# Attention: the products whose maxima are taken become pairs of 64-row tiles, high part of the query by high part of the key

## The chip, the cores and the metric

The kernel runs on one core of one Trainium2 chip. The metric is the device time of one execution in microseconds (us), the median of several runs. The engines that the text names are TensorE (PE, with its weight loads shown apart as PEld), VectorE (DVE), ScalarE (ACT), GpSimd (POOL) and SyncE (SP), which here only issues transfers.

## The reference

The program is a two-layer block over 2048 latent and 256 context tokens. The first layer mixes tokens by attention with 12 query heads and 4 key heads of 64 dimensions (and by a Fourier transform), the second by a bidirectional mLSTM scan; each is wrapped in normalisation, modulation and projections. The change lies in the attention of the latent queries over all 2304 keys:

```python
def attend(q, k, v):
    s = jnp.einsum('bqhgd,bkhd->bhgqk', q, k, preferred_element_type=jnp.float32) * (HEAD_DIM ** -0.5)
    p = jax.nn.softmax(s, axis=-1).astype(v.dtype)
    return jnp.einsum('bhgqk,bkhd->bqhgd', p, v)
```

A softmax needs a number to subtract from each query's scores before the exponential. Any number near the row's maximum does, since it cancels in the quotient.

## The kernel before

Queries and keys are split into a high and a low part of 64 rows each. In the DRAM tensor `s_q` a head has the high part of the query in rows 0 to 63 and the low part in rows 64 to 127. In SBUF, `kres[:, g]` has the high part of key head g in rows 0 to 63 and the same high part again in rows 64 to 127; `kres[:, NKV + g]` has the low part, and a row of ones.

`attention(...)` is called twice: for the 256 context queries (tag `ac_`, `LAT` false) and for the 2048 latent ones (tag `al_`, `LAT` true). The latent call goes over 48 blocks n (12 heads by 4 groups of 512 queries). For one block TensorE does four kinds of work:

- **maximum products** (`high_scores`, line 1094): 20 products x = 0 to 19 of 128 queries by up to 512 keys. Per group of 128 queries there are five, four of 512 columns and one of 256, so x = 4, 9, 14, 19 are the narrow ones. Each goes into one of three PSUM banks `al_sx` in rotation (`slots[x % 3]`), from which VectorE takes the maximum over the keys (`maxima`, line 1017). `bias` (line 1023) makes of the 20 the negated maximum of each query, and SP puts it into a row of `al_qb`.
- **scores** (lines 1106 and 1107): for j = 0 to 8, the products of two tiles of 128 keys by 512 queries, four matmuls of 512 columns per j. They already contain the negated maximum; ScalarE takes the exponential (line 962).
- **values** (line 1116): for each j two products with 64 columns of values as weights, one for each half of the array's columns, three j at a time. They are plain float32, and each is two records in the trace. The products of the two kinds above are of type fp32r, one record each.
- **folds** (lines 1128 and 1129): once a block, into the third of the banks, after which VectorE divides (lines 1038 and 1042).

The order is written out by hand in `body`: the maximum products belong to the next block, n + 1, and stand as pairs of two successive x between this block's work. With P0 to P9 for the pairs, S0 to S8 for the scores and V for a burst of values of three j (12 records), one block is

```
V  P0 S0  P1 S1  P2 S2  P3  V  P4 S3  P5 S4  P6 S5  P7  V  P8 S6  P9 S7  folds S8
```

VectorE follows with the two maxima of each pair, in the same order; between the maxima of P3 and P4 it adds two exponentials (line 1031), between P7 and P8 one more (line 1034). POOL adds the rest.

What holds a maximum product back is the bank: product x waits until the maximum of x - 3 has been taken (`sx_max`), and in each block the third bank also for the division of an earlier block. The queries of a block come by SP in `load_x` (line 896, one transfer of 128 rows into `al_qx`), two blocks ahead, in two buffers. In the first block the 20 products stand alone, ahead of everything; the last block has no pairs beside it. So 47 blocks have the order shown.

Of the kernel before, what the change touches and what calls it, by code (L numbers as in the profile page):

```python
# [20 lines left out]
F32 = mybir.dt.float32  # L21
# [5 lines left out]
P = 128  # L27
# [8 lines left out]
HD = 64  # L36
# [788 lines left out]
def attention(nc, m, a, s, keep, kres, vres, tag, q0, nq, nb, nk):  # L825
# [3 lines left out]
    LAT = NP > 1  # L829
# [6 lines left out]
    NX = nq * NS  # L836
# [4 lines left out]
    qx = m.sb(tag + "qx", [P, QB, W], F32R) if LAT else qa  # L841
# [9 lines left out]
    slots = [m.ps(tag + f"sx{i}") for i in range(3)]  # L851
    acc = m.ps(tag + "acc")
    fo = slots[2]
    NSX = 3 if LAT else 2
    assert not LAT or (NX + 1) % NSX == 0 and NX % NSX == 2
    fold_ld, ones_done, zero_done = m.sem(tag + "fold_ld"), m.sem(tag + "ones"), m.sem(tag + "zero")
    x_ld, q_ld, row_ld = (m.sem(tag + x, QB) for x in ("x_ld", "q_ld", "row_ld"))
# [6 lines left out]
    fixed = lambda n: isinstance(n, int)  # L864
# [22 lines left out]
    with nc.Block() as block:  # L887

        @block.sync
        def _(sp):  # L890
            sp.dma_start(fold[:], a["fold"]).then_inc(fold_ld, 16)

            def load_x(n, p):
                h = n // nb
                cols = bass.ds((q0 + (n % nb) * nq) * P, W)
                sp.dma_start(qx[:, p, :].bitcast(F32), s["q"][bass.ds(h, 1), :, cols].rearrange("h p n -> p (h n)")).then_inc(x_ld[p], 16)

            def load(n, p):
                h = n // nb
                cols = bass.ds((q0 + (n % nb) * nq) * P, W)  # L900
                sp.dma_start(qa[:, p, :].bitcast(F32), s["q"][bass.ds(h, 1), :, cols].rearrange("h p n -> p (h n)")).then_inc(q_ld[p], 16)
                sp.dma_start(qb[0:HD, p, :].bitcast(F32), s["q"][bass.ds(h, 1), 0:HD, cols].rearrange("h p n -> p (h n)")).then_inc(q_ld[p], 16)

            def row(n, p):
                sp.wait_ge(negm_done, n + 1)
                if fixed(n) and n == 0:
                    sp.wait_ge(zero_done, 1)
                for i in range(nq):
                    sp.dma_start(qb[HD:HD + 1, p, i * P:(i + 1) * P].bitcast(F32), negm[:, p, i:i + 1].bitcast(F32)).then_inc(row_ld[p], 16)

            def store(n, p):
                sp.wait_ge(o_done, n + 1)
                h = n // nb
                rows = bass.ds((q0 + (n % nb) * nq) * P, W)
                sp.dma_start(s["attn"][rows, bass.ds(h * HD, HD)].rearrange("(t p) d -> p t d", p=P), o[:, p % 2]).then_inc(stored[p % 2], 16)

            for n in range(QB):
                if LAT:
                    load_x(n, n)
                load(n, n)  # L920
            row(0, 0)
            if not LAT:
                for n in range(1, TOTAL):
                    row(n, n)

            def body(g, n, p, v, nxt):
                more = LAT and not (fixed(n) and n + 2 >= TOTAL)
                if more:

                    sp.wait_ge(sx_mm, (n + 1) * NX)  # L930
                    load_x(n + 2, p)
                if LAT and nxt is not None:
                    row(n + 1, 1 - p)
                if not (fixed(n) and n == 0):
                    store(n - 1, prev_p(p, 1))
                if more:

                    sp.wait_ge(st_mm, (n + 1) * NP)
                    load(n + 2, p)

            over_blocks(sp, body)
            store(TOTAL - 1, TOTAL - 1)
            for i in range(2):
                sp.wait_ge(stored[i], 16 * (TOTAL // 2))
# [136 lines left out]
        @block.tensor  # L1081
        def _(pe):
            mm = nc.tensor.matmul

            def high_scores(n, p, v, g, x):
                if x == 0:
                    pe.wait_ge(x_ld[p], (v + 1) * 16) if LAT else pe.wait_ge(q_ld[p], 32)
                if not (fixed(n) and n == 0 and x < NSX):
                    pe.wait_ge(sx_max, n * NX + (min(x - 1, 0) if LAT and x < NSX else x + 1 - NSX))
                if LAT and x == 2 and not (fixed(n) and n < 3):  # L1090
                    pe.wait_ge(o_done, n - 2)
                lo, width = spans[x % NS]
                i = x // NS
                mm(slots[x % NSX][:, 0:width], qx[:, p, i * P:(i + 1) * P], kres[:, g, lo:lo + width], start=True, stop=True).then_inc(sx_mm, 1)  # L1094

            def scores(g, n, p, v, j):
                k = n * NP + j
                if j == 0:
                    pe.wait_ge(q_ld[p], (v + 1) * 32 if LAT else 32)
                    pe.wait_ge(row_ld[p], (v + 1) * (16 * nq) if LAT else 16 * nq)  # L1100
                if not (fixed(k) and k < 2):
                    pe.wait_ge(e_done, k - 1)
                dst = st[(NP * p + j) % 2]
                for t in range(2):
                    keys = slice((2 * j + t) * P, (2 * j + t + 1) * P)
                    mm(dst[:, t, 0:W], kres[:, g, keys], qa[:, p, :], start=True, stop=False)  # L1106
                    y = mm(dst[:, t, 0:W], kres[:, NKV + g, keys], qb[:, p, :], start=False, stop=True)  # L1107
                y.then_inc(st_mm, 1)

            def values(g, n, p, j):  # L1110
                pe.wait_ge(e_done, n * NP + j + 1)
                if j == 0 and not (fixed(n) and n == 0):

                    pe.wait_ge(ot_done, n)
                for t in range(2):
                    y = mm(acc[t * HD:(t + 1) * HD, 0:W], vres[:, 2 * j + t, g, :], e[:, pair(p, j), t, :], start=(j == 0), stop=(j == NP - 1))  # L1116
                y.then_inc(pv_mm, 1)

            def folded(n, p):
                pe.wait_ge(ot_done, n + 1)  # L1120
                pe.wait_ge(asum_done, n + 1)
                if not (fixed(n) and n == 0):
                    pe.wait_ge(o_done, n)
                if LAT:
                    pe.wait_ge(sx_max, TOTAL * NX if fixed(n) and n + 2 >= TOTAL else n * NX + (2 * NX + 18))
                for i in range(nq):
                    at, cols = i * (HD + 1), slice(i * P, (i + 1) * P)
                    mm(fo[:, at:at + HD], ot[:, p % 2, cols], fold[:, 0:HD], start=True, stop=True)
                    y = mm(fo[:, at + HD:at + HD + 1], asum[:, p % 2, cols], ones[:], start=True, stop=True)
                y.then_inc(fold_mm, 1)  # L1130

            def body(g, n, p, v, nxt):
                started = not (fixed(n) and n == 0)
                last_g = (n - 1) // NB if fixed(n) else g
                if not LAT:
                    scores(g, n, p, 0, 0)
                    if started:
                        values(last_g, n - 1, p - 1, 0)
                    if n >= 2:
                        folded(n - 2, p - 2)  # L1140
                    return
                x = 0

                def some(count):
                    nonlocal x
                    if nxt is not None:
                        for i in range(x, x + count):
                            high_scores(n + 1, 1 - p, v + p, nxt, i)
                        x += count

                for j in range(NP):
                    if j == 0 and started:
                        for i in range(NP - C, NP):
                            values(last_g, n - 1, 1 - p, i)
                    if j and j % C == 0:
                        some(EXTRA)
                        for i in range(j - C, j):
                            values(g, n, p, i)
                    some(AHEAD[j])
                    scores(g, n, p, v, j)  # L1160
                    if j == 7 and started:
                        folded(n - 1, 1 - p)

            pe.wait_ge(fold_ld, 16)
            pe.wait_ge(ones_done, 1)
            for n in range(1 if LAT else TOTAL):
                for x in range(NX):
                    high_scores(n, n, 0, n // NB, x)
            over_blocks(pe, body)
            n = TOTAL - 1  # L1170
            if LAT:
                for j in range(NP - C, NP):
                    values(NKV - 1, n, 1, j)
                folded(n, 1)
            else:
                values(NKV - 1, n, n, 0)
                folded(n - 1, n - 1)
                folded(n, n)
# [882 lines left out]
```

## Time and profile before

| | |
|---|---|
| median of 3 runs | 4188.26 us (4185.9 to 4190.44) |
| the profiled execution | 4191.84 us, of which the trace's span is 4190.2 us |
| latent attention in the trace | about 872 to 2002 us |
| mean granted TensorE clock over the span | 0.929 of full speed |

The trace of one execution gives each instruction a start, a duration, and the event that ended the idle time before it. PE records overlap: a matmul's end is modelled, and the next one starts before it. So the price of a matmul in a stream is the distance from its start to the next start, and not its duration. The first matmul after a change of shape starts in the record together with its weight load, so its own streaming begins later than its start.

### The profile page before, as it was taken

The numbers are of one execution on the slowest core, as the hardware profiler recorded it, in microseconds if no ns is written. First come the engines' busy times: TensorE is split into PE (matmuls) and PEld (weight loads), VectorE is DVE, ScalarE is ACT, GpSimd is POOL, SyncE is SP. The second block draws the span as 40 slices with busy tenths as digits, with TensorE's granted clock in tenths as the row PEclk, the third lists the DMA queues.
The fourth block names the chain that finished last, engine by engine and source line by source line (L and its number), as shares of the span: only waits on it lengthen the run. The fifth ranks groups of instructions, "written<-read, shape, count | busy, mean of one in ns | idle before, by whom it ended". The sixth has DMA issues, their size and how long they took to land. (4 is left out here: it accounts for less than half of the span.)

```text
span 4190.2 us, 51199 instructions
## 1 busy us (share of the span) xinstructions
PE 3694.5 (88%) x17280; PEld 2784.6 (66%) x17280; DVE 2302.2 (55%) x3742; ACT 1339.0 (32%) x1955; POOL 1455.7 (35%) x964
## 2 busy tenths in 40 slices
PE   7999966589999999999189699999999968988687
PEld 4788754456666666665178588888877756876575
DVE  4533239756667676765637653333344335777555
ACT  3322225324444444444110132222223223655200
POOL 1100027336777767677203311000100002333243
PEclk8999986679999999999599899999999987999898
DMA  5212128511111111110244332221111115555443
GB/s 183 93 70 69 56 97 288 158 35 31 38 32 37 37 32 38 31 38 23 91 143 179 131 108 72 70 69 68 68 46 51 34 42 167 185 192 203 162 175 115
DMA packets 278209, 393.60 MB, mean 94 GB/s; under 512 B 79612, under 2 KB 167212, under 8 KB 277888
## 3 DMA queue, kind: packets, MB, share of 16 engines
q1 hardware_dynamic: 220256, 303.64, 22.1%
q10 hardware_dynamic: 47392, 50.50, 3.9%
q0 software_dynamic: 10368, 36.97, 2.2%
q8 instruction: 112, 1.84, 0.2%
q14 instruction: 81, 0.66, 0.1%
HBM read 269.71 MB, written 121.20 MB: 93 GB/s over the span
## 5 line engine op out<-in xcount | busy, mean ns | idle before, releaser
L235 PE MATMUL pj_acc<-pj_whi,pj_h_hi 128*128 128x512 f32 x2064 | 813.4, 394 | 22.8 <-DVE pj_h_lo L481 22.8
L237 PE MATMUL pj_acc<-pj_whi,pj_h_lo 128*128 128x512 f32 x2064 | 808.6, 392 | 0.0
L236 PE MATMUL pj_acc<-pj_wlo,pj_h_hi 128*128 128x512 f32 x2064 | 808.4, 392 | 0.0
L1017 DVE TENSOR_REDUCE al_mx<-al_sx 128x1 f32<-128x512 f32 (+1 forms) x960 | 562.3, 632 | 267.3 <-PE al_sx L1094 254.1
L962 ACT ACTIVATE al_e<-al_st 128x1024 f32<-128x1024 f32 x432 | 443.1, 1026 | 577.3 <-PE al_st L1107 567.8
L481 DVE TENSOR_TENSOR pj_h_lo<-pj_hall,pj_h_hi 128x1024 fp32r<-128x1024 f32 x258 | 369.2, 1432 | 352.2 <-ACT pj_h_hi L369 352.2
L431 POOL TENSOR_TENSOR pj_wlo<-pj_wst,pj_whi 128x2048 fp32r<-128x2048 f32 x28 | 128.5, 4588 | 975.8 <-ACT pj_whi L351 975.8
L992 POOL TENSOR_TENSOR al_acc_p<-al_acc_p,al_e 128x1024 f32<-128x1024 f32 x192 | 457.5, 2383 | 19.7
L235 PEld LDWEIGHTS pj_acc<-pj_whi,pj_h_hi 128*128 128x128 f32 x2064 | 391.2, 190 | 106.5 <-DVE pj_h_lo L481 26.2
L237 PEld LDWEIGHTS pj_acc<-pj_whi,pj_h_lo 128*128 128x128 f32 x2064 | 390.6, 189 | 82.4
L236 PEld LDWEIGHTS pj_acc<-pj_wlo,pj_h_hi 128*128 128x128 f32 x2064 | 391.1, 189 | 80.8
L369 ACT ACTIVATE pj_h_hi<-pj_hall 128x1024 fp32r<-128x1024 f32 x258 | 272.5, 1056 | 524.4 <-PE pj_acc L237 508.5
L1116 PE MATMUL al_acc<-al_e,vres 128*64 128x512 f32 x1728 | 402.5, 601 | 0.0
L1106 PE MATMUL al_st<-al_qa,kres 128*128 128x512 f32 x864 | 344.4, 399 | 3.6 <-DMA al_qb<-al_negm 3.2
L1107 PE MATMUL al_st<-al_qb,kres 128*128 128x512 f32 x864 | 340.0, 394 | 0.0
L1094 PE MATMUL al_sx<-kres,al_qx 128*128 128x512 f32 (+1 forms) x960 | 298.0, 393 | 9.6 <-DMA al_qx<-s_q 7.3
L492 DVE COPY pj_stage<-pj_acc 128x512 f32<-128x512 f32 x122 | 84.4, 692 | 356.5 <-PE pj_acc L237 356.5
L1094 PEld LDWEIGHTS al_sx<-kres,al_qx 128*128 128x128 f32 x960 | 171.7, 190 | 158.3 <-issue 121.9
L988 POOL TENSOR_TENSOR al_acc_p<-al_e 128x1024 f32<-128x1024 f32 x48 | 160.4, 3341 | 305.8 <-ACT al_e L962 305.8
L1116 PEld LDWEIGHTS al_acc<-al_e,vres 128*64 128x64 f32 x1728 | 111.2, 136 | 211.2 <-issue 194.8
L235 PE MATMUL mo_acc<-ow_whi,mo_y_hi 128*128 128x512 f32 x544 | 220.2, 405 | 11.4 <-DVE mo_r L1473 11.4
L1882 PE MATMUL ml_pup<-ml_vw,ml_k 128*128 128x258 f32 x576 | 170.4, 422 | 55.0 <-DVE ml_state L1836 44.6
(256 smaller groups left out, 5554.8 us busy)
## 6 DMA issues: line engine op xcount, KB each, us to landing
s_proj<-pj_stage SPq DMA_DIRECT2D x194, 256.0 KB, 2.1
pj_wst<-in_w ACTq DMA_DIRECT2D x28, 1024.0 KB, 5.4
ml_k<-s_proj SPq DMA_DIRECT2D x36, 512.0 KB, 5.7
ml_v<-s_proj SPq DMA_DIRECT2D x36, 512.0 KB, 9.6
mo_in<-s_proj SPq DMA_DIRECT2D x34, 512.0 KB, 5.9
hm_w<-in_ada_w SPq DMA_DIRECT2D x16, 1024.0 KB, 6.6
ml_q<-s_proj SPq DMA_DIRECT2D x32, 512.0 KB, 7.7
s_h<-ml_h POOLq DMA_DIRECT2D x32, 512.0 KB, 5.7
```

The source lines that it names most:

```text
L235: nc.tensor.matmul(out, s_hi, m_hi, start=start, stop=False)
L236: nc.tensor.matmul(out, s_hi, m_lo, start=False, stop=False)
L237: return nc.tensor.matmul(out, s_lo, m_hi, start=False, stop=stop)
L369: nc.scalar.activation(h_hi[:, k % RING], hall[:, :, t, :], ACT.Copy).then_inc(hi_done, 1)
L481: V.tensor_tensor(h_lo[:, k % RING], hall[:, :, t, :], h_hi[:, k % RING].bitcast(F32), ALU.subtract).then_inc(lo_done, 1)
L962: nc.scalar.activation(e[:, pair(p, j), :, :], st[(NP * p + j) % 2][:, :, 0:W], ACT.Exp).then_inc(e_done, 1)
L992: nc.gpsimd.tensor_tensor(acc_p[:], acc_p[:], e[:, pair(p, j)], ALU.add).then_inc(add_p, 1)
L1017: V.tensor_reduce(mx[:, x:x + 1], slots[x % NSX][:, 0:spans[x % NS][1]], AX.X, ALU.max).then_inc(sx_max, 1)
L1094: mm(slots[x % NSX][:, 0:width], qx[:, p, i * P:(i + 1) * P], kres[:, g, lo:lo + width], start=True, stop=True).then_inc(sx_mm, 1)
L1106: mm(dst[:, t, 0:W], kres[:, g, keys], qa[:, p, :], start=True, stop=False)
L1107: y = mm(dst[:, t, 0:W], kres[:, NKV + g, keys], qb[:, p, :], start=False, stop=True)
L1116: y = mm(acc[t * HD:(t + 1) * HD, 0:W], vres[:, 2 * j + t, g, :], e[:, pair(p, j), t, :], start=(j == 0), stop=(j == NP - 1))
```

## The change

In the latent call alone:

- A maximum product uses 64 rows of the array in place of 128. Product x with even x takes rows 0 to 63, with odd x rows 64 to 127; the built instructions carry a tile of 64 rows by 128 columns at row 0 or row 64, where they had one of 128 by 128. The number of columns (512 or 256), the banks and the order of the instructions on TensorE stay as they are.
- So that both halves have the same data, `load_x` fills both halves of `al_qx` with the high part of the query, by two transfers of 64 rows. Computed is the maximum over the high part of the query by the high part of the key; before, the whole query by the high part of the key.
- The wait for a bank is taken once a pair, by the even product, and for what the odd one needs: x waits for the maximum of x - 2, where x waited for x - 3 and x + 1 for x - 2. The pair x = 0, 1 waits for all maxima of the block before.

```diff
@@ load_x
-                sp.dma_start(qx[:, p, :].bitcast(F32), s["q"][bass.ds(h, 1), :, cols].rearrange("h p n -> p (h n)")).then_inc(x_ld[p], 16)
+                for half in (slice(0, HD), slice(HD, P)):
+                    sp.dma_start(qx[half, p, :].bitcast(F32), s["q"][bass.ds(h, 1), 0:HD, cols].rearrange("h p n -> p (h n)")).then_inc(x_ld[p], 16)
@@ high_scores
-                    pe.wait_ge(x_ld[p], (v + 1) * 16) if LAT else pe.wait_ge(q_ld[p], 32)
-                if not (fixed(n) and n == 0 and x < NSX):
-                    pe.wait_ge(sx_max, n * NX + (min(x - 1, 0) if LAT and x < NSX else x + 1 - NSX))
+                    pe.wait_ge(x_ld[p], (v + 1) * 32) if LAT else pe.wait_ge(q_ld[p], 32)
+                last = x + 1 if LAT else x
+                if not (fixed(n) and n == 0 and last < NSX) and not (LAT and x % 2):
+                    pe.wait_ge(sx_max, n * NX + (min(last - 1, 0) if LAT and last < NSX else last + 1 - NSX))
...
-                mm(slots[x % NSX][:, 0:width], qx[:, p, i * P:(i + 1) * P], kres[:, g, lo:lo + width], start=True, stop=True).then_inc(sx_mm, 1)
+                half = slice(HD * (x % 2), HD * (x % 2) + HD) if LAT else slice(0, P)
+                mm(slots[x % NSX][:, 0:width], qx[half, p, i * P:(i + 1) * P], kres[half, g, lo:lo + width], start=True, stop=True).then_inc(sx_mm, 1)
```

## Rows read from the trace of the kernel before

**Rows 1.** Windows: the latent attention, and 100 us from its middle; busy us (instructions), clock, DMA.

```profile
872.00:2002.00 1130.00, 1115.90 (x5184) 683.86 (x5184) 757.15 (x1200) 471.91 (x480) 793.37 (x336) 0.99 0.13 33
1400.00:1500.00 100.00, 100.00 (x468) 60.94 (x468) 70.98 (x111) 42.74 (x44) 68.66 (x30) 1.00 0.13 32
```

**Rows 2.** Waits from 1100 to 1800 us: who waited for whom, us, times, longest.

```profile
DVE al_mx L1017 <- PE al_sx L1094: 157.9, 111, 3.6
...
PEld al_sx L1094 <- DVE al_mx L1017: 2.3, 12, 0.2
```

**Rows 3.** PE in order of time, 1391 to 1416 us: start, us, instruction, count.

```profile
1392.44 0.40 PE L1107 MATMUL al_st<-al_qb,kres 128*128 128x512 f32 x1
1392.77 2.79 PE L1116 MATMUL al_acc<-al_e,vres 128*64 128x512 f32 x12
1395.50 0.73 PE L1094 MATMUL al_sx<-kres,al_qx 128*128 128x512 f32 x2
1396.06 0.39 PE L1106 MATMUL al_st<-al_qa,kres 128*128 128x512 f32 x1
...
1396.99 0.62 PE L1094 MATMUL al_sx<-kres,al_qx 128*128 128x512 f32 x2
1397.45 0.39 PE L1106 MATMUL al_st<-al_qa,kres 128*128 128x512 f32 x1
...
1398.36 0.51 PE L1094 MATMUL al_sx<-kres,al_qx 128*128 128x256 f32 x2
1398.70 0.40 PE L1106 MATMUL al_st<-al_qa,kres 128*128 128x512 f32 x1
...
1399.63 0.61 PE L1094 MATMUL al_sx<-kres,al_qx 128*128 128x512 f32 x2
1400.17 2.80 PE L1116 MATMUL al_acc<-al_e,vres 128*64 128x512 f32 x12
1402.90 0.61 PE L1094 MATMUL al_sx<-kres,al_qx 128*128 128x512 f32 x2
1403.35 0.40 PE L1106 MATMUL al_st<-al_qa,kres 128*128 128x512 f32 x1
...
1407.43 2.79 PE L1116 MATMUL al_acc<-al_e,vres 128*64 128x512 f32 x12
...
1415.74 2.80 PE L1116 MATMUL al_acc<-al_e,vres 128*64 128x512 f32 x12
```

**Rows 4.** Weight loads (PEld) in order of time, same stretch; in brackets idle time before, releaser.

```profile
1393.25 0.14 PEld L1116 LDWEIGHTS al_acc<-al_e,vres 128*64 128x64 f32 x2 [0.29 <-issue]
1393.68 0.14 PEld L1116 LDWEIGHTS al_acc<-al_e,vres 128*64 128x64 f32 x2 [0.29 <-issue]
...
1395.49 0.30 PEld L1094 LDWEIGHTS al_sx<-kres,al_qx 128*128 128x128 f32 x2 [0.81 <-issue]
1395.84 0.19 PEld L1106 LDWEIGHTS al_st<-al_qa,kres 128*128 128x128 f32 x1
...
1396.76 0.42 PEld L1094 LDWEIGHTS al_sx<-kres,al_qx 128*128 128x128 f32 x2
```

**Rows 5.** Weight loads at 643 us, in the modulation products (tiles of 32 columns).

```profile
643.01 0.13 PEld L138 LDWEIGHTS hm_acc<-hm_bias,hm_sel 1*32 1x32 f32 x2 [0.17 <-issue]
643.98 0.16 PEld L140 LDWEIGHTS hm_acc<-hm_w,hm_sil 128*32 128x32 f32 x8 [0.84 <-issue]
644.43 0.09 PEld L161 LDWEIGHTS hm_prow<-hm_rows,hm_sel 128*2 128x2 f32 x1 [0.30 <-issue]
644.86 0.09 PEld L161 LDWEIGHTS hm_prow<-hm_rows,hm_sel 128*2 128x2 f32 x1 [0.34 <-issue]
```

**Rows 6.** Groups by line and shape, 1100 to 1800 us: busy us, mean ns, idle before.

```profile
L1017 DVE TENSOR_REDUCE al_mx<-al_sx 128x1 f32<-128x512 f32 x489 | 319.7, 685 | 166.8 <-PE al_sx L1094 157.9
...
L1094 PEld LDWEIGHTS al_sx<-kres,al_qx 128*128 128x128 f32 x610 | 107.4, 188 | 93.2 <-issue 73.8 <-DVE al_mx L1017 2.3
...
L1116 PEld LDWEIGHTS al_acc<-al_e,vres 128*64 128x64 f32 x1102 | 70.9, 136 | 134.5 <-issue 124.5 <-ACT al_e L962 10.0
...
L1017 DVE TENSOR_REDUCE al_mx<-al_sx 128x1 f32<-128x256 f32 x123 | 51.4, 418 | 0.0
```

**Rows 7.** DVE in order of time, 1391 to 1411 us, beside the PE rows above: maxima, addition.

```profile
1396.03 3.66 DVE L1017 TENSOR_REDUCE al_mx<-al_sx 128x1 f32<-128x512 f32 x6 [3.47 <-PE al_sx L1094]
1400.06 1.29 DVE L1017 TENSOR_REDUCE al_mx<-al_sx 128x1 f32<-128x512 f32 x2 [0.36 <-PE al_sx L1094]
1401.26 2.23 DVE L1031 TENSOR_TENSOR al_acc_d<-al_e 128x1024 f32<-128x1024 f32 x1
1403.43 1.02 DVE L1017 TENSOR_REDUCE al_mx<-al_sx 128x1 f32<-128x512 f32 x2
```

**Rows 8.** Transfers: count, KB each, us from issue to landing.

```profile
al_qx<-s_q SPq DMA_DIRECT2D x48, 256.0 KB, 2.9
```

**Rows 9.** SP's queue and PE, each in order of time, at the start of the latent attention.

```profile
868.90 0.42 SPq L896 DMA_DIRECT2D al_qx<-s_q  x1
...
872.03 11.05 PE L1094 MATMUL al_sx<-kres,al_qx 128*128 128x512 f32 x20 [7.28 <-DMA al_qx<-s_q]
```

## The prediction

> **What bounds the kernel now.** I read the windows first, then the waits, then TensorE in order of time. The windows [rows 1] show TensorE busy for 1115.9 of the 1130 us of latent attention, and for all of a 100 us stretch in its middle at a granted clock of 1.00, against 71% for VectorE and 69% for GpSimd there. The waits [rows 2] say who is late: in 700 us VectorE waits 157.9 us for maximum products, TensorE's loads for maxima only 2.3 us. So in this stage time is what TensorE's stream of matmuls takes, and the change has to be priced in starts of that stream. Since records overlap, I price by distance from start to start.
>
> **What the pairs save.** P1, two products of 512 columns, takes 1396.99 to 1397.45, 0.46 us; the four scores after it take 0.91 us to 1398.36, or 0.228 each; P2, one product of 256 and one of 512, takes 0.34 us [rows 3]. A block has six pairs of the first kind and four of the second: 6 x 0.456 + 4 x 0.342 = 4.10 us. If the two products of a pair stream side by side, a pair takes as long as its wider product, 0.228, and ten take 2.28 us. Saved: 1.82 us a block.
>
> That tiles do run side by side the modulation products show [rows 5]: L138, two records of 512 columns on one tile, takes 643.01 to 643.98, 0.97 us; L140, eight such records on four column tiles, takes 643.98 to 644.86, 0.88 us. These are column tiles; no row of this trace shows two row tiles at once.
>
> **What the pairs cost.** The order on TensorE stays, but a pair now has another shape than the scores around it. What a change of shape costs can be read at the values, which use 128 x 64 tiles among 128 x 128 ones. Their loads come 0.43 us apart, two at a time [rows 4], so the six steps of a burst stream for 2.58 us. From the last score at 1392.44 to S0 at 1396.06 [rows 3] pass 3.62 us, of which stream 0.228 (score) + 2.58 (values) + 0.456 (P0) = 3.26; 0.36 us are left. From P3 at 1399.63 to S3 at 1403.35 pass 3.72 us, of which 0.456 + 2.58 + 0.342 = 3.38 stream; 0.34 are left. Each stretch has two changes of shape, so one costs 0.17 to 0.18 us. I take 0.175.
>
> The loads say what it consists of [rows 4]. Within one shape, the load for P1 begins at 1396.76, 0.23 us before its product, under the running score. After the values, PEld is idle for 0.81 us though it waits for nothing but "issue", and loads P0's weights only at 1395.49, when the values have streamed out; P0 begins after it. A change of shape thus exposes the end of the old stream and one load.
>
> Does that hold where only the rows of the tile change? [Rows 5] has one such place: L138 is built on a tile of 32 rows, L140 on 128, both 32 columns wide, with no wait between. L140's load is not drawn ahead: it comes at 643.98 after 0.84 us of idle, when L138 is done. The next load, L161's, is again on 128 rows and 32 columns, and there the load comes early, at 644.43, halfway through L140. The price there is 0.97 - 2 x 0.43 = 0.11 us, with 32 columns to load; 64 columns more cost 136 to 188 ns, 0.052 us [rows 6], so with 128 columns it would be 0.11 + 0.08 = 0.19. That fits 0.175.
>
> The Trainium skill, TensorEngine Tiling (Array Packing), Tiling Modes, has as a key property that changing the tiling mode, and not merely the tile, drains the engine. The 0.34 to 0.36 us left over around the values agree with it, and it speaks against this change.
>
> How many changes are new? Before, each of three bursts of values has one on either side: 6 a block. Now P1, P2, P5, P6 and P9 stand between scores and have two new ones each; P0, P3, P4, P7 and P8 touch values on one side, where the change was there before, and have one new one each. New: 10 + 5 = 15 a block, 15 x 0.175 = 2.63 us.
>
> **What the new wait costs.** An even product now waits for the maximum of x - 2, and the scores queue behind it. I laid VectorE beside this from P0's record at 1395.50 as zero. Now: P0 streams 0.11 to 0.34, S0 0.51 to 1.42, P1 1.60 to 1.83, and so on with 1.49 us a step; P3 ends at 4.81, the values run 4.98 to 7.56, S3 ends at 9.05, P5 would begin at 9.23. VectorE's step of two maxima is 2 x 0.685 = 1.37 us [rows 6], below 1.49, so it keeps up as far as P3. The maxima of P3 began 0.20 us after its first product (4.36) before, at 4.56 (1400.06 in [rows 7]); now at 4.81 + 0.20 = 5.01, 0.45 later. Behind them stand the addition of 2.23 us and the maximum x = 8, for which P5 waits; it ended at 1404.45 less one narrow maximum (0.42), at 8.53, and now ends at 8.98. With 0.2 us for the signal and the load, P5 begins at 9.2 and isn't held; an addition that doesn't overlap the maxima as it does here holds it by up to 0.3. I take 0.1, with 0 and 0.4 as ends. Elsewhere the maximum asked for is done by then (x = 10 for P6, x = 12 for P7).
>
> **The rest.** The query comes in two transfers for one, with the same bytes, two blocks ahead; a block lasts 22.97 us (the values at 1392.77 to the same burst of the next block at 1415.74 [rows 3]) and a transfer lands in 2.9 us [rows 8], which hides the one more issue of 0.42 us [rows 9]. Behind it on SP stands the row of negated maxima, which itself waits for a maximum that comes most of a block later. If this cover were gone, the price would be these 0.42 us a block, 20 us in all. Only the first block has no cover: 0.4 us once. Its 20 products run at VectorE's pace (20 maxima, 12.6 us) and keep it. The score products wait for nothing new.
>
> **The sum.** -1.82 + 2.63 + 0.1 = +0.91 us a block; times 47, +43 us. On the profiled execution's 4191.84 us that is 4235; this execution lies 3.6 us above the median of 4188.26, so as a median 4231 us. The ends: a change of shape at 0.19 and a hold of 0.4 give +1.43 a block, 4255; at 0.16 with no hold, +0.58, 4215.
>
> **Rivals.**
> 1. The pair costs more than one stream. (a) The weights of the two tiles load one after the other: a load of 128 columns is 2 x 0.052 = 0.104 us longer [rows 6], ten a block, 49 us, 4280. For it: all 128 columns of both halves are loaded, where the values' pairs load 64 each. Against: the values' loads come two at once in 0.14 us [rows 4]. (b) The two don't stream side by side at all, and the change doesn't do what it says: 1.82 us a block not saved, 86 us, 4317. For it only that no row shows two row tiles at once.
> 2. Faster: the change of rows is no change of shape for the loads, and a row tile's weights are drawn ahead under the running scores. Then TensorE saves 1.82 us a block, but VectorE is the bound from P1 to P7: P7 waits for the maximum x = 12, which is 0.53 + 11 x 0.685 + 2 x 0.418 + 2.23 = 11.1 us after P0 at the earliest, with P7 itself and the signals the values begin at 11.7, against 11.93 (1407.43) now [rows 3, 6, 7]. That is 0.2 us; the last two pairs save 0.3 more. 0.5 x 47 = 24 us: 4165. Deciding is whether PEld loads a pair's weights before the score ends. Against it stands L140's load [rows 5], for it that this is one place, with another number of rows. The Trainium skill, TensorE: Matmul & The Clock Gate, Part 3, says that loads are pulled ahead of running matmuls when the row group does not conflict or the background buffer is the target, and that tiles packed in one array take one matmul's time and some 4 ns per further tile; no run here shows that for row tiles.
> 3. No change: a change of shape costs only the 0.11 us of [rows 5], 128 columns or not. 15 x 0.11 - 1.82 = -0.17 us a block, which VectorE's chain takes back: 4185 to 4190.
>
> **How the numbers follow.** What a measurement of this kernel can tell from no change is about 0.2%, 8.4 us. The forecast has 0.55 (own range 4215 to 4255), rival 1a 0.14, 1b 0.07, rival 2 0.13, rival 3 0.11. So slower 0.76, within 0.2% 0.11, faster 0.13. A range from 4178 to 4300 leaves out rival 2 (0.13) and rival 1b (0.07).
>
> **What would show it.** Right: in the new trace PEld is idle ahead of each pair and each score after it; the distance from a score to the next score across a pair is 0.55 to 0.6 us where it was 0.46; the two products of a pair start together; a block takes 23.9 us. Wrong: a pair's loads start 0.2 us ahead of it, under a score (rival 2); the pair's two starts are 0.1 or 0.23 us apart (rival 1); or TensorE's wait for maxima grows to a microsecond a block, when VectorE's chain was mis-laid.

## The result, and the profile after

The changed kernel takes 4278.57 us (median of 4 runs, 4274.14 to 4284.94) where the kernel before took 4189.35 in the same comparison: 1.0214 times as long, interval 1.0196 to 1.0232, or 89.2 us more. The forecast was 4231 us, 43 us more. The direction was right; the size was about half of what came, and the missing half has two large causes and a small one, which the profile of after shows and the experiments below take apart.

The windows of after, beside [rows 1] (columns as there):

```profile
872.00:2090.00 1218.00, 1172.47 (x5180) 584.62 (x5180) 810.12 (x1198) 471.06 (x480) 783.67 (x336) 0.99 0.12 31
1400.00:1500.00 100.00, 97.75 (x437) 48.69 (x435) 68.12 (x102) 39.56 (x42) 65.37 (x28) 1.00 0.13 32
```

The granted clock is what it was, and VectorE and GpSimd do less in 100 us than before; fewer matmuls pass in the same time, 437 records where [rows 1] has 468. TensorE was busy for all of the 100 us before; now 2.25 us are idle. The latent attention, from its first product to its last output, went from 1130 us (872.03 to 2002) to 1220 us (872.56 to 2092): 90 us longer, which is the whole difference, so nothing has to be looked for elsewhere.

TensorE in order of time, beside [rows 3]: V is a burst of values (x12), and the lines of 64 rows are pairs.

```profile
1394.65 2.80 PE L1119 MATMUL al_acc<-al_e,vres 128*64 128x512 f32 x12
...
1398.36 0.39 PE L1109 MATMUL al_st<-al_qa,kres 128*128 128x512 f32 x1
1398.59 0.39 PE L1110 MATMUL al_st<-al_qb,kres 128*128 128x512 f32 x1
1398.91 0.50 PE L1097 MATMUL al_sx<-kres,al_qx 64*128 64x512 f32 x2
1399.34 0.50 PE L1109 MATMUL al_st<-al_qa,kres 128*128 128x512 f32 x1
1399.68 0.39 PE L1110 MATMUL al_st<-al_qb,kres 128*128 128x512 f32 x1
...
1402.45 2.79 PE L1119 MATMUL al_acc<-al_e,vres 128*64 128x512 f32 x12
...
1406.42 0.39 PE L1110 MATMUL al_st<-al_qb,kres 128*128 128x512 f32 x1
1407.40 0.50 PE L1097 MATMUL al_sx<-kres,al_qx 64*128 64x512 f32 x2 [0.59 <-DVE al_mx L1018]
...
1411.67 2.80 PE L1119 MATMUL al_acc<-al_e,vres 128*64 128x512 f32 x12
1419.52 2.79 PE L1119 MATMUL al_acc<-al_e,vres 128*64 128x512 f32 x12
```

A block, from V at 1394.65 to the same burst at 1419.52, takes 24.87 us, 1.90 more than the 22.97 of [rows 3]; 1.90 x 47 = 89 us. That is nearly, but not quite, where the 89 us lie: the blocks aren't all like this one (the wait at P9 varies, and so did B before), and over the whole trace the time from the first burst to the last grew from 1093.4 to 1178.2 us, by 85. The other 5 lie ahead of the first burst (below).

I cut the block at its bursts into three stretches: A from V over P0 to P3 to the next V, B over P4 to P7, and C over P8, P9, the folds and S8. In the rows above B is 1394.65 to 1402.45 (7.80), C 1402.45 to 1411.67 (9.22), and then comes the next block's A, 1411.67 to 1419.52 (7.85). Before, A, B and C took 7.40, 7.26 and 8.31 us [rows 3] (B varies there; its mean over all blocks is 7.30).

Around one pair the price can be read. The last score starts at 1398.59, and 0.228 us is what a score takes from start to start within one shape; the pair starts at 1398.91, 0.09 us later than that. The score after the pair, at 1399.34, takes 0.34 to the next one where 0.228 is its stream: 0.11 of load. The pair, its load inside the record, takes 0.43 to that score, which is 0.11 of load, 0.228 of stream and 0.09 once more. So each change of shape costs 0.09 + 0.11 = 0.20 us, and the two products of a pair take one stream.

The loads of the same moment, beside [rows 4]:

```profile
1398.37 0.19 PEld L1110 LDWEIGHTS al_st<-al_qb,kres 128*128 128x128 f32 x1
1398.90 0.19 PEld L1097 LDWEIGHTS al_sx<-kres,al_qx 64*128 64x128 f32 x2 [0.35 <-DVE al_mx L1018]
1399.34 0.19 PEld L1109 LDWEIGHTS al_st<-al_qa,kres 128*128 128x128 f32 x1 [0.25 <-issue]
1399.44 0.19 PEld L1110 LDWEIGHTS al_st<-al_qb,kres 128*128 128x128 f32 x1
```

PEld is idle ahead of the pair (0.35) and ahead of the score after it (0.25): neither load is drawn ahead under the running stream, though the load at 1399.44, within one shape, is. The two loads of a pair are done in 0.19 us, which is what one takes. Wherever a pair follows a score and isn't held, the distance is 0.32 to 0.33 us, in this trace as in that of experiment two, so the 0.09 are the same at every place.

The waits of 700 us, beside [rows 2]:

```profile
DVE al_mx L1018 <- PE al_sx L1097: 176.9, 227, 3.6
PEld al_sx L1097 <- DVE al_mx L1018: 90.3, 199, 1.0
...
PE al_sx L1097 <- DVE al_mx L1018: 15.9, 28, 0.6
```

TensorE's loads waited 2.3 us for maxima before, and now 90.3. Most of that is no wait: the 0.35 of idle time ahead of each pair is the running stream and its end, put down to the last semaphore that came. The row to read is the third one. 28 times in 700 us, once a block, TensorE itself stands 0.57 us (15.9 / 28) before a pair. It is P9, at 1407.40 above: 0.98 us after the score ahead of it, where 0.32 is the unheld distance, so it is held for 0.66 us. VectorE and GpSimd show what P9 waits for:

```profile
1402.45 1.02 DVE L1018 TENSOR_REDUCE al_mx<-al_sx 128x1 f32<-128x256 f32 x2 [0.17 <-PE al_sx L1097]
1403.38 3.36 DVE L1035 TENSOR_TENSOR al_acc_d<-al_acc_d,al_e 128x1024 f32<-128x1024 f32 x1
1406.67 2.29 DVE L1018 TENSOR_REDUCE al_mx<-al_sx 128x1 f32<-128x512 f32 x4
```

```profile
1403.31 2.35 POOL L989 TENSOR_TENSOR al_acc_p<-al_e 128x1024 f32<-128x1024 f32 x1 [8.03 <-ACT al_e L963]
```

VectorE's second addition, between the maxima of P7 and of P8, takes 3.36 us, and P9 asks for a maximum of P8, queued behind it. The same two instructions in the kernel before (VectorE, then GpSimd):

```profile
1408.24 1.22 DVE L1034 TENSOR_TENSOR al_acc_d<-al_acc_d,al_e 128x1024 f32<-128x1024 f32 x1
```

```profile
1408.29 3.41 POOL L988 TENSOR_TENSOR al_acc_p<-al_e 128x1024 f32<-128x1024 f32 x1 [5.88 <-ACT al_e L962]
```

Before, VectorE began 0.05 us ahead of GpSimd, ran for 1.22, and GpSimd's addition took 3.41. After, GpSimd begins 0.07 us ahead, runs for 2.35, and VectorE's takes 3.36. Whoever comes second ends about when the first's time and its own are both over: 2.35 + 1.22 - 0.07 = 3.50, near the 3.36, and before 1.22 + 2.35 - 0.05 = 3.52, near the 3.41. The Trainium skill, SBUF — State Buffer, section SBUF: two separate sides, says that VectorE (with two operands in SBUF) and GpSimd take a pair of ports as a lock, for a whole instruction, and that the later one stands still; both rows agree, to 0.14 us.

The order turned in every one of the 47 blocks. Measured from the burst of values ahead of them, VectorE's addition begins 0.81 us in before and 0.93 us in after; GpSimd's begins 0.86 to 0.94 us in before and 0.77 to 0.86 after. The place of the pair P7 fits both. GpSimd waits for an exponential of S5, which stands ahead of P7, and the burst behind P7 starts 0.08 us later after that score (0.75 us after its last matmul, 0.67 before); VectorE's addition stands behind the maxima of P7, and these wait for it (0.17 in the row at 1402.45).

One piece more lies in the first block, whose 20 products stand alone. [Rows 9] has them as one run of 11.05 us; now each pair waits for the pair before it:

```profile
872.56 0.80 PE L1097 MATMUL al_sx<-kres,al_qx 64*128 64x512 f32 x2 [7.56 <-DMA al_qx<-s_q]
874.11 0.80 PE L1097 MATMUL al_sx<-kres,al_qx 64*128 64x512 f32 x2 [0.75 <-DVE al_mx L1018]
...
885.73 0.79 PE L1097 MATMUL al_sx<-kres,al_qx 64*128 64x512 f32 x2 [0.78 <-DVE al_mx L1018]
```

From the first product to the first score pass 19.3 us where it was 16.2. In the experiments below it is 19.3 to 19.9 in each kernel with the new wait and 16.2 in each without, so the wait costs 3.1 us here, once. From there to the first burst pass another 7.6 us against 5.9. The granted clock is 0.50, the 1.2 GHz level, when that stretch begins, and rises within it: before it is 0.90 over 891 to 895 us, in after it is still 0.50 there and 0.64 over 895 to 900. So the work runs at the lower level for longer. In experiment two, which has the same pairs, the clock is 0.85 over 891 to 895 us and the stretch takes 6.2, so most of this piece isn't a price of the change.

### The profile page after: what moved, and what is told of

Same layout as the page of the kernel before. It is cut to its first block and busy times, and to the rows that moved or that the text cites. A ratio compares the mean times of both kernels' runs of the same rounds, so it can differ in the third digit from the quotient of the medians.

```text
span 4279.3 us, 51022 instructions
## 1 busy us (share of the span) xinstructions
PE 3754.5 (88%) x17280; PEld 2687.9 (63%) x17280; DVE 2356.1 (55%) x3742; ACT 1338.1 (31%) x1955; POOL 1445.4 (34%) x964
## 5 line engine op out<-in xcount | busy, mean ns | idle before, releaser
L993 POOL TENSOR_TENSOR al_acc_p<-al_acc_p,al_e 128x1024 f32<-128x1024 f32 x192 | 494.7, 2577 | 19.7
L1109 PE MATMUL al_st<-al_qa,kres 128*128 128x512 f32 x864 | 386.4, 447 | 3.8 <-DMA al_qb<-al_negm 3.3
L1097 PE MATMUL al_sx<-kres,al_qx 64*128 64x512 f32 (+1 forms) x960 | 243.3, 481 | 41.5 <-DVE al_mx L1018 33.9
L1097 PEld LDWEIGHTS al_sx<-kres,al_qx 64*128 64x128 f32 x960 | 90.7, 186 | 284.0 <-DVE al_mx L1018 160.1
L989 POOL TENSOR_TENSOR al_acc_p<-al_e 128x1024 f32<-128x1024 f32 x48 | 113.1, 2356 | 405.3 <-ACT al_e L963 405.3
L1109 PEld LDWEIGHTS al_st<-al_qa,kres 128*128 128x128 f32 x864 | 162.6, 188 | 118.8 <-issue 97.8
```

The source lines that it names most:

```text
L993: nc.gpsimd.tensor_tensor(acc_p[:], acc_p[:], e[:, pair(p, j)], ALU.add).then_inc(add_p, 1)
L1097: mm(slots[x % NSX][:, 0:width], qx[half, p, i * P:(i + 1) * P], kres[half, g, lo:lo + width], start=True, stop=True).then_inc(sx_mm, 1)
```

## The experiments

Each is compared with the kernel before. My theory from here on (it leaves the first block out): (1) a change of shape costs 0.20 us and not 0.175, 15 x 0.20 - 1.82 = 1.2 us a block; (2) P9 is held by 0.66 us a block, because the order of the two additions turned round. Rivals were that the pair's joint wait holds TensorE, that the pairs don't stream side by side, and that the pairs cost something of their own (a load, a bank) beside the change of shape.

**One: each product waits for itself.** The changed kernel with the old waits:

```diff
-                last = x + 1 if LAT else x
-                if not (fixed(n) and n == 0 and last < NSX) and not (LAT and x % 2):
+                last = x
+                if not (fixed(n) and n == 0 and last < NSX):
```

> The changed kernel with each maximum product waiting for its own bank again (x for the maximum of x - 3), the shapes and the loads of the change kept. Theory A: the 0.66 us for which P9 is held in each block come from VectorE's second addition (1.2 us before, 3.3 us now, because GpSimd has the memory port first); product 19 must wait for the maximum of 16 in any case, so the time stays, 4270 to 4285 us. Rival: the earlier wait of the even product is what costs; then the hold goes, 47 x 0.66 = 31 us, about 4248 us.

Measured 4277.6 us, ratio 1.0208 (1.0188 to 1.0228), beside the 1.0214 of the changed kernel. TensorE at P9:

```profile
1406.21 0.49 PE L1097 MATMUL al_sx<-kres,al_qx 64*128 64x512 f32 x1
1406.88 0.38 PE L1097 MATMUL al_sx<-kres,al_qx 64*128 64x256 f32 x1 [0.17 <-DVE al_mx L1018]
1407.19 0.50 PE L1109 MATMUL al_st<-al_qa,kres 128*128 128x512 f32 x1
```

The even product goes at once, the odd one stands 0.67 us behind it, and the scores stand behind the odd one. The joint wait is not the cause of the hold at P9; what is late is VectorE.

**Two: VectorE's addition first.** The changed kernel; GpSimd's first addition waits for VectorE's second one:

```diff
+                pool.wait_ge(add_d, n * 2 + 2)
```

> The changed kernel with one wait more on GpSimd: its first addition of a block waits until VectorE's second addition is done. Theory A: that addition takes 1.2 us again, the maxima of P8 follow at once, P9 is not held, 47 x 0.66 = 31 us less: 4243 to 4255 us; GpSimd starts 1.2 us later, which it has room for. Rival (the hold comes from the pair's wait, or the addition is off the path): 4270 to 4285 us, or more if GpSimd's later start holds the exponentials.

Measured 4254.31 us, 1.0154 (1.0136 to 1.0172), 62.9 us over before where the changed kernel has 89.2. VectorE's second addition by line and shape (count, busy us, mean ns), 1100 to 1800 us, first of the changed kernel, then of this one:

```profile
L1035 DVE TENSOR_TENSOR al_acc_d<-al_acc_d,al_e 128x1024 f32<-128x1024 f32 x28 | 93.4, 3335 | 0.0
```

```profile
L1036 DVE TENSOR_TENSOR al_acc_d<-al_acc_d,al_e 128x1024 f32<-128x1024 f32 x29 | 35.2, 1216 | 0.0
```

and the waits for maxima in the same stretch, of which TensorE's own row is gone:

```profile
PEld al_sx L1098 <- DVE al_mx L1019: 73.9, 203, 0.4
```

C is 8.55 us where it was 9.22, A and B are 7.84 and 7.81 as in the changed kernel. So the hold costs 24 to 26 us by the times. By the traces it is 29: from the first burst to the last pass 1149.1 us here and 1178.2 in the changed kernel. The two profiled executions themselves lie 28 us apart (4280.96 and 4252.84), so the medians' 24 to 26 differ from the traces by what one run differs from the next. What is left, 24.20 us a block against 22.97, gives the price of a change of shape once more: (1.23 + 1.82) / 15 = 0.203 us; over all blocks, (1149.1 - 1093.4) / 47 = 1.19 us, it is 0.200. The 73.9 us of the loads' "wait" stand although nothing is held, which shows what that row was.

**Three: GpSimd's addition first, in the kernel before.** The hold alone, with the old products:

```diff
+                    dve.wait_ge(add_p, n * 5 + 1)
```

> The kernel before with the opposite order forced: VectorE's second addition waits until GpSimd's first addition of the block is done; 128-row products and their waits as before. Theory A: the addition ends 2.4 us later, the maximum of 16 with it, and product 19 is held by some 0.8 us a block in the kernel before too: 4215 to 4235 us. Rival: who goes first doesn't matter to TensorE, 4185 to 4195 us.

Measured 4228.4 us, 1.0096 (1.0076 to 1.0115): +37 us without any pair. C takes 9.17 us where it took 8.31, and TensorE's wait is the same one as in the changed kernel:

```profile
PE al_sx L1095 <- DVE al_mx L1017: 17.4, 29, 0.6
```

So the order of two additions, in a kernel that differs in nothing but the wait that turns it, is worth 37 us, where the whole change was forecast at 43. Here the addition doesn't lose a race: it is made to wait until GpSimd's is done and then takes 1.23 us, and it ends 4.56 us after its burst began, where it ends 4.29 after in the changed kernel. That may be why the hold costs more here; it wasn't tested, and that P9 comes later in the changed kernel, by the pairs ahead of it, may add to it.

**Four: both products on one half.** The changed kernel with rows 0 to 63 for either product of a pair. Everything else, the shape changes included, is as in the changed kernel:

```diff
-                half = slice(HD * (x % 2), HD * (x % 2) + HD) if LAT else slice(0, P)
+                half = slice(0, HD) if LAT else slice(0, P)
```

> The changed kernel with both products of a pair on the same tile (rows 0 to 63), so that they have 64 rows and the changes of shape but can't stream side by side. If the pairs of the change do stream side by side, this takes back the 1.82 us a block: 4278.6 + 86, less up to 14 us by which a slower stream eases the hold of P9: 4345 to 4365 us. Rival: row tiles never ran side by side and the change's cost is that; then it stays at 4275 to 4285 us.

Measured 4358.98 us, 1.0403 (1.038 to 1.0426), 80 us over the changed kernel, where 1.82 us a block would be 86. Where nothing is held, the count comes out: A and B take 8.51 and 8.64 us, 1.49 more than in the changed kernel, where the streams of P0 to P7 make 1.48. C stays at 9.2, since its slower pairs wait less at P9 (about 0.3 us in place of 0.66). Loads and matmuls of P1 (first PEld, then PE):

```profile
1397.10 0.29 PEld L1097 LDWEIGHTS al_sx<-kres,al_qx 64*128 64x128 f32 x2 [0.36 <-issue]
1397.76 0.19 PEld L1109 LDWEIGHTS al_st<-al_qa,kres 128*128 128x128 f32 x1 [0.37 <-issue]
```

```profile
1397.10 0.73 PE L1097 MATMUL al_sx<-kres,al_qx 64*128 64x512 f32 x2
1397.76 0.50 PE L1109 MATMUL al_st<-al_qa,kres 128*128 128x512 f32 x1
```

From the pair to the score pass 0.66 us, not 0.43: one more stream of 0.23. With two halves the pair does stream side by side, its saving of 1.82 us a block is real, and without it the change would have cost nearly twice as much. The Trainium skill, TensorE: Matmul & The Clock Gate, Part 3, says that tiles packed in one array take about the time of one matmul; for two row tiles this pair of runs agrees.

**Five and six: which pairs pay.** In both, five of the ten pairs remain, the other products are on 128 rows again (from a third copy of the query, `qw`), and GpSimd waits as in experiment two, so that no hold mixes in. Five keeps those beside values, with one new change of shape each; six keeps those between scores, with two.

```diff
+    PAIRED = (0, 3, 4, 7, 8)          # five; six: (1, 2, 5, 6, 9)
...
+                two = LAT and x // 2 in PAIRED
+                half = slice(HD * (x % 2), HD * (x % 2) + HD) if two else slice(0, P)
...
```

> Only the five pairs that touch a burst of values (P0, P3, P4, P7, P8) are pairs of 64-row tiles; the other five are products of 128 rows with the whole query (loaded beside, one transfer more), and GpSimd's first addition waits for VectorE's second one as in e2, so that the order of the two plays no part. If the price goes by changes of shape at 0.20 us: 5 new ones, 1.0 us, less 3 x 0.228 + 2 x 0.114 = 0.91 us of streams: +0.09 us a block, 4 us above the kernel before (-5 to +12). Rival: each pair costs the same wherever it stands, half of the 63 us of e2: +31 us.

Measured 4214.97 us, 1.0061 (1.0047 to 1.0074): +22 us, outside of what was expected. A and C are as computed (7.38 and 8.28 us, against 7.40 and 8.31 before), but B takes 7.47, 7.74 or 8.10 in different blocks. In the slow ones it is the same lock at another place: VectorE's first addition, between P3 and P4, meets another of GpSimd's, and P5 waits behind it (VectorE, then GpSimd).

```profile
1412.22 2.33 DVE L1036 TENSOR_TENSOR al_acc_d<-al_e 128x1024 f32<-128x1024 f32 x1
```

```profile
1412.20 1.27 POOL L1004 TENSOR_TENSOR al_asum<-al_acc_p 128x512 f32<-128x512 f32 x1
```

GpSimd begins 0.02 us ahead, and VectorE's addition takes 2.33 us in place of 1.22.

> The complement: only the five pairs between scores (P1, P2, P5, P6, P9) are pairs of 64-row tiles, all else as in e5. By changes of shape: 10 new ones, 2.0 us, less 0.91 us of streams: +1.09 us a block, 51 us above the kernel before (43 to 60). Rival (the same price for each pair): +31 us. If the terms add up, e5 and e6 together make e2's +63 us.

Measured 4253.48 us, 1.0147 (1.0131 to 1.0162): +61 us, A 7.91, B 7.67, C 8.57, or 24.15 a block. Five pairs with ten changes cost almost as much as all ten pairs with fifteen (experiment two, +63). Worked out: 10 x 0.203 = 2.03, less 0.91 saved (half of 1.82), is 1.12 us a block, 53 us; the stretches give 1.18, and the first block adds its 3 us once. A rival in which the price goes by the number of pairs, +31, falls.

**Seven: five without the lock.** Experiment five, with GpSimd's sum of line 1004 made to wait for VectorE's first addition of the next block (but for the last block):

```diff
+                if not (fixed(n) and n == TOTAL - 1):
+                    pool.wait_ge(add_d, n * 2 + 3)
```

> e5 with one more wait on GpSimd: its last addition of a block (into asum) waits until VectorE's first addition of the next block is done. In e5 the stretch from P4 to P7 lasts 7.47, 7.74 and 8.10 us in three successive blocks, while the others repeat to 0.02 us, and P5 waits there for the maximum behind VectorE's first addition (2.33 us beside GpSimd's asum). Theory: that hold is what e5 has above its +4 us; the stretch becomes 7.43 to 7.47 us in every block and the kernel lies -5 to +12 us from the kernel before. Rival: P5's hold comes from the pair's wait alone, or a 64-row pair beside values costs more than 0.20 us a change; then it stays at +18 to +26 us.

Measured 4204.88 us, 1.0031 (1.002 to 1.0043): +14, a little above what was expected. The first addition now takes its own time in all blocks,

```profile
L1038 DVE TENSOR_TENSOR al_acc_d<-al_e 128x1024 f32<-128x1024 f32 x30 | 36.7, 1224 | 3.9 <-POOL al_acc_p L1000 3.9
```

and B is 7.43 to 7.50 in all blocks but the second and the last, which has no pairs. That confirms the cause of the miss in five. From burst to burst the stage is now 6 us longer than before, which is what the changes of shape make of it (5 x 0.203 - 0.91 = 0.10 us a block, 5 us); the time is 14 us longer. The other 8 us lie outside these stretches. Some 3 of them are the first block, where the pairs' wait costs the same 3.1 us as in the changed kernel. The rest lies in parts of the program that the edit doesn't touch (behind the latent attention 2193.1 us, 2188.4 before) and stays open.

**Eight: the new wait alone.** The kernel before, with the waits of the change and nothing else:

```diff
-                if not (fixed(n) and n == 0 and x < NSX):
+                last = x + 1 if LAT else x
+                if not (fixed(n) and n == 0 and last < NSX) and not (LAT and x % 2):
```

> The kernel before with the new wait alone: 128-row products as before, but the even product of a pair waits for what the odd one needs. By the count of the maxima this holds TensorE at most where the odd product was held already: within 0.2% of the kernel before, 4183 to 4199 us. Rival: the earlier wait by itself holds P5 behind VectorE's first addition by 0.2 to 0.4 us a block: 10 to 19 us slower.

Measured 4201.87 us, 1.0023 (1.0013 to 1.0033): +9 us, outside of what was expected and just short of the rival's 10 to 19. The waits show where the larger part lies:

```profile
PEld al_sx L1095 <- DVE al_mx L1017: 8.5, 30, 0.5
```

Once a block a pair waits for maxima, for 0.28 us in the mean; it is P5, behind the first addition, and B takes 7.42 us in the mean where it took 7.30, 6 us in all. The first block makes 4 more. The hold at P5 is the very one that the prediction put at 0.1 us a block. In the changed kernel it isn't there: its first addition takes 1.22 us in the mean of 700 us, where it took 2.29 before. GpSimd's sum, which it met before (1401.14 to 1402.41, the addition at 1401.26 in [rows 7]), is over there when it begins (1394.00 to 1395.28, the addition at 1395.96), and B has just the 0.50 that the pairs cost.

**Nine: fewer changes of shape.** If a change of shape costs 0.175 us or more, the old kernel has something to give: six of them a block, around three bursts of values. The kernel before, with its 128-row products, but one burst of nine j and not three of three:

```diff
-    RING, QB = 6, 2 if LAT else TOTAL
-    U = 3 if LAT else 1
+    RING, QB = 9 if LAT else 6, 2 if LAT else TOTAL
+    U = 1
...
-    AHEAD = (2, 2, 2, 2, 2, 2, 2, 2, 0) if LAT else (0,)
+    AHEAD = (2, 2, 2, 2, 2, 2, 2, 2, 2) if LAT else (0,)
...
```

One pair stands ahead of the burst, the nine others beside the scores; both of VectorE's additions stand at the end of the block's order, beside the burst, and the negated maximum and the folds stand one j later.

> What the price of a change of shape points to, on the kernel before (128-row products, its waits): the values of a block in one burst of nine j in place of three bursts of three, with nine buffers for the exponentials in place of six, one pair of maximum products ahead of the burst and one before each j, VectorE's two additions of a block behind its last maxima, beside the burst. Two changes of shape a block in place of six: 4 x 0.175 = 0.7 us less, 47 x 0.7 = 33 us: 4150 to 4165 us. Rival: nine steps of scores and pairs in a row run at VectorE's pace (1.37 us for two maxima, as long as TensorE's step), the hand-over between them costs 0.1 us and more at each, and the gain is gone or turned: 4185 us or more.

Measured 4151.58 us, 0.9902 (0.9885 to 0.9918): 40 us faster than the kernel before and 127 faster than the changed one. TensorE:

```profile
1375.15 0.72 PE L1094 MATMUL al_sx<-kres,al_qx 128*128 128x512 f32 x2
1375.80 7.95 PE L1116 MATMUL al_acc<-al_e,vres 128*64 128x512 f32 x36
1383.68 0.73 PE L1094 MATMUL al_sx<-kres,al_qx 128*128 128x512 f32 x2
```

and VectorE beside it:

```profile
1375.98 3.36 DVE L1031 TENSOR_TENSOR al_acc_d<-al_e 128x1024 f32<-128x1024 f32 x1
1379.38 3.27 DVE L1034 TENSOR_TENSOR al_acc_d<-al_acc_d,al_e 128x1024 f32<-128x1024 f32 x1
1382.57 1.27 DVE L1017 TENSOR_REDUCE al_mx<-al_sx 128x1 f32<-128x512 f32 x2
```

The block takes 22.25 us (the burst at 1375.80 to the next at 1398.05), 0.72 less than 22.97; four changes of shape less, at the 0.175 of those around the values, are 0.70. The edit moves more than the bursts, so the match is a sum that fits and not a cause shown by itself. VectorE comes second twice in this block, 3.36 and 3.27 us (in the mean of 700 us 2.55 and 3.25), and TensorE's matmuls have no row of waits for a maximum: the burst of 7.95 us covers the additions, and the first maxima come right behind it.

## Why the prediction was half right

Point by point, in the order of its sum:

- **What bounds.** TensorE's stream does bound, and starts of records were the right measure: 1.90 us for the block shown, and 85 of the 89 us from the first burst to the last.
- **The saving, 1.82 us a block.** Right. Experiment four takes it away: 80 us in all, and in A and B, where nothing is held, the counted streams to 0.01 us.
- **Fifteen new changes of shape.** The number is right, and so is the rule that a change of rows alone, 128 to 64, ends the drawing ahead of loads, for which [rows 5] was the only place. Six, with ten changes in five pairs, costs what the count says.
- **The price of one, 0.175 us: the first step that failed.** It was mis-sized. It is 0.20: 0.09 past the old stream's last start-to-start and 0.11 of load. My 0.34 to 0.36 us for two changes came from the way into the values and out of it, and the way in loads 64 columns ([rows 4], 0.14 us) where all new ones load 128 (0.19); that this is the reason is argued and not tested. The prediction had the better figure, 0.19 by [rows 5, 6], and took the lower one. The pairs were forecast at 0.81 us a block, 38 us, and measured (experiment two against before, first burst to last) at 1.19, 56 us: 18 of the missing 46 us.
- **The hold, 0.1 us at P5: the second step that failed**, in the sentence "Elsewhere the maximum asked for is done by then". That sentence looked at P6 and P7 and left out P9; and the second addition, whose length decides there, isn't in the prediction at all. It took 1.22 us before, where it began 0.05 to 0.13 us ahead of GpSimd's, and takes 3.34 in the mean now that it begins behind. Measured is a hold of 0.66 us at P9 (the stretch C: 0.91 more than before, of which 0.25 are its pairs) and none at P5, so that the 0.1 forecast there, 5 us, falls away. By the traces the hold is 29 us, 24 more than forecast; by the times it is 24 to 26.
- **The rest.** The transfers and the second query load cost nothing that shows, as forecast: TensorE's waits in 700 us have no transfer among them. But "Its 20 products run at VectorE's pace ... and keep it" is wrong of the first block: the new wait costs 3.1 us there, a small third miss. Another 1.7 pass up to the first burst, at the lower clock in this trace.

By the traces: forecast 38 (pairs) + 5 (hold) = 43; measured 56 (pairs) + 29 (hold) + 5 (first block, wait and clock) = 90, where the times show 89.

**Rivals.** 1a gave 4280 us, 1.4 from the measured time, and is nevertheless wrong: it wanted the two loads of a pair one after the other, and they are done together in 0.19 us, the time of one. Its 49 us stood by chance near the 46 that were missing: luck, and no support for it. 1b falls with experiment four, which is that case and lies 80 us higher. Rival 2, loads drawn ahead, falls with the idle time of PEld ahead of each pair; rival 3, 0.11 us a change, with the 0.20.

**The signs that it named.** PEld idle ahead of pair and score, and the two starts together: seen. The price of a pair among scores was to be 0.55 to 0.6 us; from the score at 1398.59 to the second score after the pair at 1399.68 pass 1.09, less two streams 0.63. The block was to be 23.9 us; it is 24.87, and 24.20 where the hold is taken out. The last sign, TensorE's wait for maxima at a microsecond a block, "when VectorE's chain was mis-laid", is the one that came true, at P9, with 0.57 us a block.

## What to carry to other kernels

Count changes of tile shape on TensorE before counting columns: among 128 x 128 work, two products of 512 columns on two half tiles save 0.23 us and pay 0.40, so by this count they would pay only in company of their own kind (not tried here), and the kernel with the odd shapes grouped, one burst for three, gained 40 us without any new product. Price a change of shape by what it loads on the side where it is added. And where VectorE and GpSimd both start an addition within a few tenths of a microsecond, write down who is first and what the other order costs, because a change elsewhere can turn it; put such additions where a long stream covers both orders, as in experiment nine.

## What was not expected of the hardware

- A change from 128 to 64 rows, at 128 columns, costs as much as one of columns does and a little more: 0.20 us, where those around the values cost 0.17 to 0.18. Of the 0.20, 0.09 passes before the load starts.
- A race that was won by 0.05 to 0.13 us is worth 24 to 29 us of 4190 where the change turned it by accident; the same order forced by a wait, in a kernel otherwise unchanged, costs 37 (experiment three). VectorE's addition goes from 1.22 to 3.36 us; its maxima, which read PSUM, keep their pace beside GpSimd's additions (four in 2.29 us after, beside one of them; four in 2.27 before, with GpSimd idle).
- The waits of TensorE's loads for maxima grow to 90 us in 700 without a hold of that size: a load that can't be drawn ahead is shown as waiting for the last semaphore. With the hold gone the row still reads 73.9.
